# A hybrid encoder layer on eight cores: low parts of the weights written over their raw tiles, and only the diagonal blocks of the scan's triangle sent to DRAM

## What was changed

Raw tile and low part now share one address: the raw tensor is freed in the allocator and the low part placed over it, and GpSimd's subtraction writes over its own input. There are three such slots in the first stage and five later, in the same memory as before; the high parts keep two and three slots. A load waits for the products of the tile that held its slot, no more for GpSimd. Of lt, eight transfers a step, one for each block of 16 rows over all eight heads, carry the 16x16 diagonal blocks only, into a DRAM tensor in the order in which one contiguous transfer reads them back.

```diff
--- before.py
+++ after.py
@@ -154,21 +154,21 @@
 LAST_UNIT = {x.tile: u for u, x in enumerate(UNITS)}
 N_TILES_FIRST = UNITS[N_FIRST].tile
 RING_FIRST, RING = 2, 3
-assert N_TILES_FIRST % RING_FIRST == 0
+LOW_FIRST, LOW = 3, 5
+assert N_TILES_FIRST % RING_FIRST == 0 and N_TILES_FIRST % LOW_FIRST == 0
 
 
 def weight_slot(t):
     return t % RING_FIRST if t < N_TILES_FIRST else (t - N_TILES_FIRST) % RING
 
 
-def raw_slot(t):
-
-    ahead = N_TILES_FIRST + RING_FIRST
-    return 0 if t <= ahead else (t - ahead) % 2
-
-
-RAW_BEFORE = [[b for b in range(t) if raw_slot(b) == raw_slot(t)] for t in range(len(TILES))]
-LAST_IN_SLOT = {t: max([b for b in range(t) if weight_slot(b) == weight_slot(t)], default=None) for t in range(len(TILES))}
+def low_slot(t):
+
+    return t % LOW_FIRST if t < N_TILES_FIRST else (t - N_TILES_FIRST) % LOW
+
+
+LAST_IN_SLOT, LAST_IN_LOW = ({t: max([b for b in range(t) if slot(b) == slot(t)], default=None) for t in range(len(TILES))}
+                             for slot in (weight_slot, low_slot))
 SQUARED = [u for u in range(N_FIRST, N_BESIDE) if UNITS[u].kind in "kq"]
 
 SHARE = (8, 5, 5, 10, 5, 8, 8, 14, 8, 8, 16, 10, 22)
@@ -213,26 +213,41 @@
         return hi[:, :, at:at + BW], lo[:, :, at:at + BW]
 
 
+def low_ring(nc, sh, scope, slots):
+
+    for n in slots:
+        with nc.sbuf_tensor(f"w_raw{n}", [P, KT, P], F32) as raw:
+            sh.w_raw.append(raw)
+        sh.w_lo.append(scope.enter_context(nc.sbuf_tensor(f"w_lo{n}", [P, KT, P], F32R)))
+
+
+def raw_weight(sh, t):
+
+    return sh.w_raw[low_slot(t)][:, :, :]
+
+
 def split_weight_high(act, sh, t):
 
-    act.wait_ge(sh.w_in[raw_slot(t)], (len(RAW_BEFORE[t]) + 1) * 16)
+    act.wait_ge(sh.w_in[t % 2], (t // 2 + 1) * 16)
     if LAST_IN_SLOT[t] is not None:
         act.wait_ge(sh.unit_ps, LAST_UNIT[LAST_IN_SLOT[t]] + 1)
-    act.activation(sh.w_hi[weight_slot(t)][:, :, :], sh.w_raw[raw_slot(t)][:, :, :], ACT.Copy).then_inc(sh.w_hi_done, 1)
+    act.activation(sh.w_hi[weight_slot(t)][:, :, :], raw_weight(sh, t), ACT.Copy).then_inc(sh.w_hi_done, 1)
 
 
 def split_weight_low(pool, sh, t):
 
     pool.wait_ge(sh.w_hi_done, t + 1)
-    pool.tensor_tensor(sh.w_lo[weight_slot(t)][:, :, :], sh.w_raw[raw_slot(t)][:, :, :], sh.w_hi[weight_slot(t)][:, :, :].bitcast(F32),
+    pool.tensor_tensor(sh.w_lo[low_slot(t)][:, :, :], raw_weight(sh, t), sh.w_hi[weight_slot(t)][:, :, :].bitcast(F32),
                        ALU.subtract).then_inc(sh.w_lo_done, 1)
 
 
 def load_weight(sp, a, sh, t):
 
-    if RAW_BEFORE[t]:
-        sp.wait_ge(sh.w_lo_done, RAW_BEFORE[t][-1] + 1)
-    sp.dma_start(sh.w_raw[raw_slot(t)][:, :, :], a["w_tiles"][TILES[t], :, :, :]).then_inc(sh.w_in[raw_slot(t)], 16)
+    if t >= 2:
+        sp.wait_ge(sh.w_in[t % 2], t // 2 * 16)
+    if LAST_IN_LOW[t] is not None:
+        sp.wait_ge(sh.unit_ps, LAST_UNIT[LAST_IN_LOW[t]] + 1)
+    sp.dma_start(raw_weight(sh, t), a["w_tiles"][TILES[t], :, :, :]).then_inc(sh.w_in[t % 2], 16)
 
 
 def multiply_unit(pe, sh, u, bank, m0, m1):
@@ -241,7 +256,7 @@
     hi, lo = sh.x_parts(x.block)
     part = columns(x.block) if x.kind == "z" else slice(0, OW if x.block == OWN_B else BW)
     width = part.stop - part.start
-    w_hi, w_lo = sh.w_hi[weight_slot(x.tile)], sh.w_lo[weight_slot(x.tile)]
+    w_hi, w_lo = sh.w_hi[weight_slot(x.tile)], sh.w_lo[low_slot(x.tile)]
     for m in range(m0, m1):
         k, n = m // 3, m % 3
         w, v = ((w_hi, hi), (w_hi, lo), (w_lo, hi))[n]
@@ -400,16 +415,16 @@
                         load_weight(sp, a, sh, 1)
                         load_weight(sp, a, sh, 2)
                     for u in units:
+                        if LAST_UNIT[UNITS[u].tile] == u and u + 1 < N_FIRST:
+                            load_weight(sp, a, sh, UNITS[u].tile + LOW_FIRST)
                         if u >= 2:
                             store(u - 2)
-                        if LAST_UNIT[UNITS[u].tile] == u and u + 1 < N_FIRST:
-                            load_weight(sp, a, sh, UNITS[u].tile + RING_FIRST + 1)
                 sp.wait_ge(gct_done, 2)
                 sp.dma_start(sh.gc_rows[0:P, :], gct[:, 0, :]).then_inc(gc_stored, 16)
                 sp.dma_start(sh.gc_rows[P:NSH, :], gct[0:NSH - P, 1, :]).then_inc(gc_stored, 16)
                 store(N_FIRST - 2)
                 store(N_FIRST - 1)
-                load_weight(sp, a, sh, N_TILES_FIRST + RING_FIRST)
+                load_weight(sp, a, sh, N_TILES_FIRST + LOW_FIRST - 1)
                 for n in range(NACC):
                     sp.wait_ge(stored[n], N_FIRST // NACC * 16)
                 sp.wait_ge(gc_stored, 32)
@@ -812,6 +827,11 @@
     return x[:, parity, 0:SUB * P].rearrange("q (i c) -> q i c", c=P)[:, :, 0:SUB]
 
 
+def block_rows(dram, b):
+
+    return dram.rearrange("(two h m) i c -> two m i h c", two=2, h=H)[b % 2, b // 2]
+
+
 def odd_diagonal(dram):
 
     x = dram.rearrange("h (b x) -> (h b) x", x=SUB * P + 2 * SUB)
@@ -834,7 +854,9 @@
         pair = lambda name, shape=quad: [sb(f"{name}_{d}", shape) for d in range(2)]
         ring = lambda name, count, shape=quad: [pair(f"{name}{n}", shape) for n in range(count)]
         self.k, self.v, self.dmat = ring("k", NK), pair("v"), pair("dmat")
-        self.lt, self.tm = ring("lt", 2), ring("tm", 2)
+        self.lt_both = [sb(f"lt{n}", [P, H, P]) for n in range(2)]
+        self.lt = [[both[:, lane_heads(d), :] for d in range(2)] for both in self.lt_both]
+        self.tm = ring("tm", 2)
         self.xm = pair("xm")
         self.x_odd, self.x_turned = sb("x_odd", quad), sb("x_turned", quad)
         self.kd, self.vp, self.r = pair("kd"), pair("vp"), pair("r")
@@ -847,10 +869,11 @@
         self.l_blocks, self.t_blocks = sb("l_blocks", [n_blocks, SUB, SUB]), sb("t_blocks", [n_blocks, SUB, SUB])
         self.x_blocks, self.product = sb("x_blocks", [n_blocks, SUB, SUB]), sb("product", [n_blocks, SUB * SUB // 4])
         self.k_in = [sems(f"k_in{n}") for n in range(NK)]
-        self.v_in, self.gc_in, self.q_in, self.o_stored, self.lt_stored, self.tm_in = map(sems, (
-            "v_in", "gc_in", "q_in", "o_stored", "lt_stored", "tm_in"))
+        self.v_in, self.gc_in, self.q_in, self.o_stored, self.tm_in = map(sems, (
+            "v_in", "gc_in", "q_in", "o_stored", "tm_in"))
 
         sem = lambda name: sh.es.enter_context(nc.semaphore("sc_" + name))
+        self.lt_stored = sem("lt_stored")
         (self.cleared, self.arg_done, self.eb_done, self.d_done, self.kk_ps, self.kq_ps, self.kT_ps, self.vT_ps,
          self.kd_done, self.vp_done, self.lt_done, self.lb_in, self.substituted, self.t_ready, self.t_stored,
          self.t_packed, self.lt_packed, self.turn_ps, self.turned, self.at_done, self.qs_done, self.m_ps,
@@ -900,17 +923,14 @@
             sp.dma_start(sc.v[d][:, :, :], sh.rows[ORDER[n], 1, :, lane_heads(d), :]).then_inc(sc.v_in[d], 16)
     fill(0)
     if is_step(e):
-        for d in range(2):
-            sp.wait_ge(sc.lt_done, lane(e + 1, d))
-            sp.dma_start(sh.l_rows[e % 2][lane_heads(d), 0:P * P].rearrange("u (p c) -> p u c", c=P), sc.lt[e % 2][d][:, :, :]
-                         ).then_inc(sc.lt_stored[d], 16)
-        for d in range(2):
-            sp.wait_ge(sc.lt_stored[d], (e + 1) * 16)
+        sp.wait_ge(sc.lt_done, lane(e + 1, 1))
+        for b in range(NSUB):
+            sub = slice(b * SUB, (b + 1) * SUB)
+            sp.dma_start(block_rows(sh.l_rows[e % 2], b), sc.lt_both[e % 2][sub, :, sub]).then_inc(sc.lt_stored, 16)
+        sp.wait_ge(sc.lt_stored, (e + 1) * NSUB * 16)
         if e:
             sp.wait_ge(sc.t_ready, e)
-        for odd in range(2):
-            q = slice(odd * H * NSUB // 2, (odd + 1) * H * NSUB // 2)
-            sp.dma_start(sc.l_blocks[q, :, :], diagonal(sh.l_rows[e % 2], odd)).then_inc(sc.lb_in, 16)
+        sp.dma_start(sc.l_blocks[:, :, :], sh.l_rows[e % 2]).then_inc(sc.lb_in, 16)
     fill(1)
     if is_step(g):
         for d in range(2):
@@ -1346,7 +1366,7 @@
             dve.wait_ge(sc.d_done, lane(e + 1, d))
             dve.wait_ge(sc.kk_ps, lane(e + 1, d))
             if e >= 2:
-                dve.wait_ge(sc.lt_stored[d], (e - 1) * 16)
+                dve.wait_ge(sc.lt_stored, (e - 1) * NSUB * 16)
             for u in range(HG):
                 last = dve.scalar_tensor_tensor(sc.lt[e % 2][d][:, u, :], quads(sc.A[d])[:, u, :], scalar(sh, e, d, "w", u),
                                                 sc.dmat[d][:, u, :], ALU.mult, ALU.mult)
@@ -1399,7 +1419,7 @@
         ins.then_inc(sc.substituted, 1)
         pool.wait_ge(sc.substituted, done[0])
 
-    pool.wait_ge(sc.lb_in, (e + 1) * 32)
+    pool.wait_ge(sc.lb_in, (e + 1) * 16)
     if e:
         pool.wait_ge(sc.t_stored, e * 48)
     chained(pool.tensor_scalar(t[:, :, :], l_turned[:, :, :].rearrange("q s c -> q c s"), -1.0, None, ALU.mult))
@@ -1544,15 +1564,15 @@
             @block.sync
             def _(sp):
                 step_loads(sp, sh, sc, -2, lambda q: None)
```

(28 more changed lines are left out.)

## The program it belongs to

```python
h = rmsnorm(x, norm_w[l])
proj = jnp.einsum('bsd,de->bse', h, w_in[l])
...
decay = jnp.where(tril, jnp.exp(jnp.where(tril, diff, 0.0)), 0.0)
kb = k * beta[..., None]
lmat = jnp.where(strict, jnp.einsum('bhncd,bhnsd->bhncs', kb, k) * decay, 0.0)
eye = jnp.eye(CHUNK, dtype=jnp.float32)
tinv = lax.linalg.triangular_solve(eye + lmat, jnp.broadcast_to(eye, lmat.shape),
                                   left_side=True, lower=True, unit_diagonal=True)
u = jnp.einsum('bhncs,bhnsd->bhncd', tinv, v * beta[..., None])
w = jnp.einsum('bhncs,bhnsd->bhncd', tinv, kb * jnp.exp(gc)[..., None])
```

## Baseline

| what | before |
|---|---|
| median of 3 runs | 1128.69 us (1123.98 to 1145.1) |
| profiled execution | 1124.73 us |
| its slowest core's span | 1122.9 us (cores 1101.7 to 1122.9) |
| TensorE busy | 971.3 us, 86% |
| VectorE, ScalarE, GpSimd busy | 755.5, 639.4, 502.7 us |
| mean granted TensorE clock of the cores | 0.941 to 0.951 |
| 320 to 1052 us (units beside the scan) | TensorE busy 649.77 us, clock 0.95, DMA share 0.51 |
| a weight tile's load, issue to landing | 4.3 us median, 88 times |

### Its profile

One profiled execution on the slowest core, in us unless ns is written; L12 is line 12 of the kernel. 1 busy time (PEld: TensorE's weight loads), 2 busy tenths in 40 slices (PEclk: granted clock), 3 DMA queues, 4 the chain that ended last, 5 costly groups with the idle time before them and its releaser, 6 DMA issues. The chain is left out here.

```text
span 1122.9 us, 21970 instructions; the slowest of 8 cores (1101.7 to 1122.9 us)
## 1 busy us (share of the span) xinstructions
PE 971.3 (86%) x8110; PEld 906.3 (81%) x8110; DVE 755.5 (67%) x1488; ACT 639.4 (57%) x1440; POOL 502.7 (45%) x713
## 2 busy tenths in 40 slices
PE   2799799979786998999999898988778988899887
PEld 1688688879785997988999897888778877889765
DVE  3889878789744577887777595687845453553584
ACT  4677677337454565666777576576535544434662
POOL 2344444111247543675366457445726656651010
PEclk9899989989977898999999998999979998899899
DMA  6644333222364455445653565565464465532562
GB/s 187 173 121 137 110 86 90 77 71 81 88 155 117 135 163 142 133 132 149 170 155 93 171 193 150 159 176 135 116 205 129 129 198 130 147 112 70 169 222 96
DMA packets 176138, 153.66 MB, mean 137 GB/s; under 512 B 56080, under 2 KB 143520, under 8 KB 175008
## 3 DMA queue, kind: packets, MB, share of 16 engines
q1 hardware_dynamic: 150128, 138.23, 43.3%
q10 hardware_dynamic: 25904, 14.03, 4.1%
HBM read 115.23 MB, written 36.99 MB: 136 GB/s over the span
## 5 line engine op out<-in xcount | busy, mean ns | idle before, releaser
L227 POOL TENSOR_TENSOR w_lo<-w_raw,w_hi 128x1024 fp32r<-128x1024 f32 x88 | 214.5, 2440 | 345.1 <-ACT w_hi L221 343.5
L268 DVE SCALAR_TENSOR_TENSOR be_acc<-own_raw,vecs_sb,be_acc 128x256 f32<-128x256 f32 x288 | 214.9, 750 | 31.4 <-ACT be_acc L256 23.6
L268 DVE SCALAR_TENSOR_TENSOR fi_acc<-fi_row,vecs_sb,fi_acc 128x256 f32<-128x256 f32 x256 | 177.8, 705 | 35.5 <-ACT fi_acc L256 28.4
L248 PE MATMUL bank<-fi_x_hi,w_hi 128*128 128x260 f32 x512 | 153.1, 299 | 3.7 <-POOL fi_x_lo L540 3.4
L248 PE MATMUL bank<-fi_x_hi,w_lo 128*128 128x260 f32 x512 | 148.7, 290 | 0.0
L248 PE MATMUL bank<-fi_x_lo,w_hi 128*128 128x260 f32 x512 | 148.6, 290 | 0.0
L248 PE MATMUL bank<-x_late_hi,w_hi 128*128 128x260 f32 x384 | 116.6, 304 | 18.9 <-POOL w_lo L227 10.5
L221 ACT ACTIVATE w_hi<-w_raw 128x1024 fp32r<-128x1024 f32 x88 | 93.7, 1064 | 53.2 <-DMA w_raw<-in_w_tiles 53.2
L248 PE MATMUL bank<-x_own_hi,w_hi 128*128 128x272 f32 (+1 forms) x384 | 115.8, 302 | 7.8 <-POOL w_lo L227 7.8
L248 PE MATMUL bank<-x_own_lo,w_hi 128*128 128x272 f32 (+1 forms) x384 | 115.6, 301 | 0.0
L248 PE MATMUL bank<-x_late_lo,w_hi 128*128 128x260 f32 x384 | 114.9, 299 | 0.0
(11 more groups left out here) (236 smaller groups left out, 2287.5 us busy)
## 6 DMA issues: line engine op xcount, KB each, us to landing
w_raw<-in_w_tiles SPq DMA_DIRECT2D x88, 512.0 KB, 4.3
sc_k<-kvq_rows SPq DMA_DIRECT2D x36, 256.0 KB, 4.3
sc_dmat<-gc_rows SPq DMA_DIRECT2D x36, 256.0 KB, 5.8
l_rows<-sc_lt SPq DMA_DIRECT2D x36, 256.0 KB, 5.3
sc_tm<-t_rows SPq DMA_DIRECT2D x36, 256.0 KB, 4.7
sc_v<-kvq_rows SPq DMA_DIRECT2D x36, 256.0 KB, 6.6
kvq_rows<-be_acc ACTq DMA_DIRECT2D x69, 128.0 KB, 3.4
kvq_rows<-fi_acc SPq DMA_DIRECT2D x64, 128.0 KB, 3.4
```

Source lines behind the costliest of these rows:

```text
L227: pool.tensor_tensor(sh.w_lo[weight_slot(t)][:, :, :], sh.w_raw[raw_slot(t)][:, :, :], sh.w_hi[weight_slot(t)][:, :, :].bitcast(F32), ALU. ...
L248: last = pe.matmul(bank[:, 0:width], w[:, k, :], v[:, k, part], start=(m == 0), stop=(m == 3 * KT - 1))
L268: dve.scalar_tensor_tensor(acc, row[:, at + tap:at + tap + OWN], sh.conv(x.block, tap, CONV_TILE[x.kind] + x.h), acc, ALU.mult, ALU.add).t ...
```

## Forecast, written ahead of the run

TensorE was taken to set the pace from 320 to 1052 us, so only its waits could be won. Of 39.2 us for join rows and low parts, 60%, 23 us, was expected back: 1105 us, range 1088 to 1122.

## Timing with the edit

Change in run time: +0.85%.

| what | before | after |
|---|---|---|
| median of 20 runs each | 1121.07 us (1116.03 to 1162.85) | 1130.71 us (1127.81 to 1170.85) |
| ratio to the kernel before, 95% interval | | 1.0085 (1.0070 to 1.0101) |
| slowest core's span in the profile | 1122.9 us | 1130.9 us |
| mean of the eight spans | 1112.1 us | 1121.8 us |
| mean granted clock of the eight cores | 0.947 | 0.937 |

The change made the kernel 0.85% slower. TensorE runs the same 8110 recorded instructions on every core and is busy 7.0 us longer in the mean with them; less data moves; the clock is lower. Ratios compare undisturbed runs only, while the medians are of all runs.

A forecast was written before the change was run, and what follows sets the result against it.

The forecast's parts named there:

- a lower clock: From 320 to 1052 us, the rest of the 39.2 us may turn into a granted clock below 0.95; no size given.
- the chain of waits: Beside the scan, TensorE's 39.2 us of waits lead back to SyncE's 278.4 us queue wait for low parts, which goes.
- what the freed queue is worth: From 320 to 1052 us, 60% of TensorE's 39.2 us of waits comes back, 23 us; the queue gains some five a step.
- the eight transfers: Each scan step, lt's store moves 64 KB, not 512 KB; six more issues add about 2.3 us; transfers gain about a microsecond.
- the first stage hardly changes: Before the scan, a tile keeps TensorE busy some 14 us and its load lands in 4.3, so hardly any change.
- The strongest way to the other side: In 18 scan steps, 64-byte pieces land 3 us later; joins wait 54 us in all, less the queue's gain: 1155 us.

## Review

### Why the prediction was wrong

The prediction was 1105 us, a gain of 2% on the 1128.69 us known then, from freeing SyncE's queue: 60% of the 39.2 us for which TensorE waited for low parts of weights and for join rows (the rows that come back from DRAM for the triangle's first join) were to come back. The kernel became 0.85% slower (ratio 1.0085, interval 1.0070 to 1.0101).

**The main cause.** The change also issues each weight load one tile later: at the end of tile t it loads t+4, where the kernel before loaded t+5. Beside the scan a load stands in one order with SyncE's wait for the triangles that GpSimd inverts (253.6 us in all, up to 17.5 at once). So ScalarE waited 72.6 us for raw tiles instead of 41.1, made the squares of keys and queries that come behind them in its order late, and TensorE waited 15.7 us for squares instead of 3.3. With the load of t+5 put back in the changed kernel, and nothing else, ScalarE's wait was 17.8 us, TensorE's 0.9 us, and the kernel took 0.9787 of the kernel before (0.9732 to 0.9842, from four runs). The two ratios, 0.9787 / 1.0085, put the price of the one tile at 3.0%. They come from two sets of runs; a near copy of the changed kernel, with only the first stage's stores ahead of the loads, measured 1.0031 (0.9997 to 1.0065) in a third, and with that the price is 2.4%.

**Where the tile hurts.** The loss lies between the scan's steps 7 and 9, near 645 to 737 us (11.0 us). In its first part the query tiles are multiplied (626 to 688 us on core 5), which serve one unit each instead of two, so a lead of a tile is half as long. That this is the reason fits the place but had no run of its own. In the stage of the own tokens, with one unit to a tile throughout, the kernel with loads a tile earlier gains 9.8 us on the kernel before, and the changed one 0.4.

**The lower clock adds to the price.** TensorE's 7.33 us gap before the squares at 696.6 us was followed by products 0.22 us apart instead of 0.12, and the granted clock of 640 to 745 us on that core was 0.89, against 0.95 before and 0.97 with the loads a tile earlier. The Trainium skill, "TensorE: Matmul & The Clock Gate", section "HAM oscillation — how this bites in real kernels", tells the same of a kernel whose TensorE stood idle for a transfer in each tile: each wait is followed by work at half rate. This trace agrees, with ScalarE's squares in the transfer's place. What it costs shows in TensorE's busy time for the same instructions, in means over the cores: 963.6 us before, 970.6 after and 959.2 with the loads a tile earlier. So 7.0 of the 9.8 us that the mean span lost are slower work, and 2.8 are idle time; of the 31.2 us between the changed kernel and the one with earlier loads, 11.4 are slower work and 19.8 idle time. ((1 - clock) x span gives 58.6, 70.9 and 51.3 us, but also counts stretches in which TensorE stood idle.) The prediction counted a lower clock only as a place where gain could vanish, with no number.

**Step: the chain of waits.** The prediction said that SyncE's waits for low parts hold the queue up, and that TensorE's waits for join rows and low parts end with them. Right: SyncE no longer waits 278.4 us for low parts, and those two waits of TensorE fell from 39.2 to 14.9 us, 62% where 60% was said. The 60% had been chosen and not worked out, so that agreement is luck. On GpSimd's side the freed queue was put at some five microseconds a step and the transfers at one; GpSimd's wait for the blocks fell by 44.7 us in the mean over the cores, 2.5 for each of 18 steps. From the first product beside the scan to step 7 the changed kernel catches up 9.2 us.

**Step: what the freed queue is worth.** It was put at 23 us of time, 60% of those two waits. This is the step that failed. The two waits gave back 25.2 us in the mean over the cores, but all of TensorE's waits from 320 to 1052 us together stayed as they were, 80.9 us before and 80.4 after, as it now waited for ScalarE (13.8 us more), for VectorE (6.6) and for the rest (4.6). An in-order queue that stops waiting for one thing arrives earlier at the next: 253.6 us before the triangles, where it had been 58.0. The loads stand behind them. The prediction read that a load now waits only for a product long done, and did not compare the tile index in the two versions of the diff. With the index kept, the kernel measured 0.9787, which is the 2% that was forecast; its first stage loses 5.6 us all the same, which the forecast had at nothing, so that this size fits is in part luck.

**Step: the eight transfers.** The prediction gave them about a microsecond a step on GpSimd's chain. Right in sign when they are alone: the kernel before with only them took 0.9945 of its time (0.9917 to 0.9973), 6 us over 18 steps. In the changed kernel no gain shows. There the eight issues took 3.67 us together, some 2.8 us more than two of 0.43 us (2.3 was said). The store's landing went from 5.3 to 1.8 us and the reading's from 3.0 to 2.2, but with the weights' half alone the store, still whole, already lands in 2.9 us. GpSimd's wait for the blocks, 140.8 us before in the mean over the cores, is 79.7 with the weights' half alone and 96.1 with both halves; the weights' half alone measured 1.0004 of the kernel before (0.9972 to 1.0036). Whether the transfers add to the loss of the changed kernel stays open, as its 1.0085 comes from another set of runs.

**Step: the first stage hardly changes.** This is the stage before the scan. The prediction took a tile's 14 us of products as slack for its load. The stage lost 5.7 us (its last product at 299.4 us before, 305.1 after, medians over the cores). The slack was misread: a product's span is 0.28 us, but products start 0.12 us apart, so the sum of spans counts time twice. The 64 units between 30 and 299 us give 4.2 us a unit, 8.4 for a tile of two, not 14. But this did not bring the loss: on core 5 ScalarE waited 12.0 us for raw tiles in that stage before and not at all after. With the first stage's order and waits put back it ended at 302.1 us; with only the stores ahead of the loads, at 304.9. So the load's earlier start explains about half, and the rest is open. In what way it costs time is not shown: of the 5.9 us in the mean over the cores, 3.8 are longer busy time for the same instructions and 2.1 idle time, and the waits for squares grew only from 10.8 to 12.9 us.

**The strongest way to the other side** was said to be late landings of the small pieces. They landed sooner (1.8 us against 5.3). The slower side came by the load's place in the queue, which the prediction did not name.

**A miss of the explanation too.** By the same explanation, loads a tile later in the kernel before should have cost 0.7 to 2%; measured was 0.9895 (0.9840 to 0.9950), a gain. The same edit cut SyncE's waits for low parts from 278.4 to 55.9 us. The kernel before paid for its lead with a blocked queue; the changed one bought a free queue with its lead; the changed kernel with its loads a tile earlier, at 0.9787, has both.

### What to carry to other kernels

When a change takes a wait out of an in-order queue, list what comes next in that queue, and compare for each load the index that is loaded with the index that is finished: a lead of one tile was worth more here (2.4 to 3.0%) than the change gained with the lead kept (2.1%). Add up all waits of the limiting engine and not only those that the change is to remove: here 25.2 us of them were exchanged for others. Price a new TensorE gap as the gap and the slower work behind it (here 6.9 and 3.9 us between steps 7 and 9), and look for it where tiles serve the fewest units. Before slack is taken from a sum of product spans, check the distance of their starts.

### What the runs showed of the hardware that was not expected

Eight transfers of 128 pieces of 64 bytes cost SyncE 3.67 us to issue together and landed in 1.8 us (median), against 5.3 us for the two wide ones of 256 KB in the kernel before. The size of the pieces is only a part of that: with only the weights' half of the change the two wide ones landed in 2.9 us, and with only the pieces changed the eight took 3.0. The weight loads' landing rose from 4.3 to 6.0 us (median of 88) although less data moved. It rose to 6.3 us with lt stored whole too, so the small pieces are not the reason; loads now leave in pairs, as at 664.90 and 688.46 us, but whether that is the reason was not tried.
